# Two transfers per wide expert place, cut by tokens instead of by columns, in a two-layer hybrid trunk with a mixture of experts

## The diff under test

The two transfers of a wide place are cut otherwise. Before, one of them held columns 0 to 511 of all 128 token rows and the other columns 512 to 1023: 128 pieces of 2 KB each, and a step of 4 KB between them in DRAM. After, one holds token rows 0 to 63 whole and the other rows 64 to 127: 64 pieces of 4 KB each, which lie one behind the other in DRAM and on 64 partitions in SBUF. Bytes, number of transfers, queue, semaphores, counts and waits stay. Narrow places are untouched: their two transfers hold 64 pieces of 2 KB each.

```diff
                         src = x_rows[RANK_AT[p]][:, half * 512:(half + 1) * 512]
+                        part = slice(half * (CAP // 2), (half + 1) * (CAP // 2))
                         if p in WIDE_AT:
-                            act.dma_start(x_tok[n][:, half * 512:(half + 1) * 512], src).then_inc(x_tok_loaded[n], 16)
+                            act.dma_start(x_tok[n][part], x_rows[RANK_AT[p]][part]).then_inc(x_tok_loaded[n], 16)
                         else:
...
                         dst = y_rows[RANK_AT[p]][:, half * 512:(half + 1) * 512]
+                        part = slice(half * (CAP // 2), (half + 1) * (CAP // 2))
                         if p in WIDE_AT:
-                            act.dma_start(dst, y_tok[n][:, half * 512:(half + 1) * 512]).then_inc(y_tok_stored[n], 16)
+                            act.dma_start(y_rows[RANK_AT[p]][part], y_tok[n][part]).then_inc(y_tok_stored[n], 16)
                         else:
```

## The program it belongs to

```python
for i in range(DEPTH):                       # DEPTH = 2
    ...                                      # the mixer of the layer: RG-LRU and gated DeltaNet, or GLA
    hp = _rms_norm(xp, norm2_g[i]) * (1.0 + sc2p) + sh2p
    hs = _rms_norm(xs, norm2_g[i]) * (1.0 + sc2s) + sh2s
    xp = xp + g2p * _moe(hp, router_w, router_b, moe_w_gate[i], moe_w_up[i], moe_w_down[i])
    xs = xs + g2s * _moe(hs, router_w, router_b, moe_w_gate[i], moe_w_up[i], moe_w_down[i])

def _moe(h, router_w, router_b, w_gate, w_up, w_down):
    ...                                      # gates: the two experts of each token, and their weights
    hid = jax.nn.silu(jnp.einsum('btd,edf->btef', h, w_gate)) * jnp.einsum('btd,edf->btef', h, w_up)
    hid = hid * gates[..., None].astype(h.dtype)
    return jnp.einsum('btef,efd->btd', hid, w_down)
```

## Baseline

| | |
|---|---|
| time before, median of 3 runs | 1793.92 us (1790.57 to 1795.79) |
| the profiled execution: its own time, and its span | 1794.58 us, 1792.7 us |
| PE busy | 1569.7 us, 88% of the span |
| ACT busy | 471.9 us, 26% |
| DMA, whole program | 354.20 MB, mean 198 GB/s |
| wide loads (2 layers) | 16 transfers of 256 KB |
| wide stores (2 layers) | 24 transfers of 256 KB |

### Its profile

One profiled execution on the slowest core, in us unless ns is written; L12 is line 12 of the kernel. 1 busy time (PEld: TensorE's weight loads), 2 busy tenths in 40 slices (PEclk: granted clock), 3 DMA queues, 4 the chain that ended last, 5 costly groups with the idle time before them and its releaser, 6 DMA issues.

```text
span 1792.7 us, 19855 instructions
## 1 busy us (share of the span) xinstructions
PE 1569.7 (88%) x7352; PEld 931.4 (52%) x7352; DVE 525.9 (29%) x1292; ACT 471.9 (26%) x893; POOL 146.3 (8%) x188
## 2 busy tenths in 40 slices
PE   5798988979998897996999998499999879999974
PEld 3464566745556685545433333457776554333324
DVE  1657732335675232013000000263332330000002
ACT  1325532222454222022111111254331311111111
POOL 0000011200000111001000000103232010000001
PEclk8899966679998666997999999789999979999997
DMA  9121235232224463136699997600303557999962
GB/s 366 61 92 59 95 141 189 90 129 77 83 71 145 155 235 136 48 131 262 249 406 402 412 387 302 234 5 12 153 12 128 202 190 277 402 413 397 402 250 106
DMA packets 65334, 354.20 MB, mean 198 GB/s; under 512 B 7952, under 2 KB 8208, under 8 KB 28240
## 3 DMA queue, kind: packets, MB, share of 16 engines
q1 hardware_dynamic: 47888, 316.13, 45.0%
q10 hardware_dynamic: 13888, 24.13, 4.0%
q0 software_dynamic: 3456, 12.58, 1.9%
HBM read 331.30 MB, written 27.27 MB: 200 GB/s over the span
## 4 chain that ended last, share of the span: by engine, by line
PE 69%; DMA 10%; DVE 9%; ACT 5%; issue 4%; SPq 1%; ACTq 0%; POOL 0%; DVEq 0%; POOLq 0%
PE bank L721 9%; PE bank L962 8%; PE bank L980 5%; PE bank L1013 5%; PE bank L896 5%; DMA work<-ws 5%; DMA ring<-ws 4%; PE bank L1174 3%; PE bank L601 3%; PE bank L1025 3%; PE bank L1250 2%; PE bank L1185 2%; PE bank L607 2%; PE bank L950 2%; PE bank L826 1%
## 5 line engine op out<-in xcount | busy, mean ns | idle before, releaser
L721 PE MATMUL bank<-hT,ring 128*128 128x384 f32 x768 | 269.6, 509 | 16.6 <-issue 10.6
L721 PEld LDWEIGHTS bank<-hT,ring 128*128 128x128 f32 x768 | 150.5, 200 | 126.7 <-issue 26.8
L2195 DVE TENSOR_TENSOR work<-bank,work 128x512 f32<-128x512 f32 x12 | 8.3, 693 | 307.7 <-PE bank L962 307.7
L962 PE MATMUL bank<-work 128*128 128x512 f32 x192 | 91.5, 630 | 6.4 <-DMA work<-ws 6.1
L962 PE MATMUL bank<-ring,work 128*128 128x512 f32 x192 | 89.3, 618 | 8.5 <-DMA ring<-ws 8.5
L896 PE MATMUL bank<-mix,ring 128*128 128x384 f32 x256 | 85.0, 496 | 8.7 <-DVE mix L2065 8.7
L1174 PE MATMUL bank<-hT,ring 128*128 128x384 f32 x256 | 86.9, 500 | 2.0 <-ACT work L1579 1.4
L601 PE MATMUL bank<-ring,small 128*32 128x256 f32 x768 | 71.7, 529 | 18.1 <-DMA ring<-ws 18.1
L980 PE MATMUL bank<-work 128*64 128x512 f32 x320 | 75.5, 597 | 5.7 <-DMA work<-ws 5.7
L2197 DVE TENSOR_TENSOR work<-bank,work 64x512 f32<-64x512 f32 x20 | 13.7, 684 | 223.0 <-ACT work L1507 145.7
L896 PEld LDWEIGHTS bank<-mix,ring 128*128 128x128 f32 x256 | 49.6, 194 | 44.0 <-DVE mix L2065 9.3
(11 more groups left out here) (382 smaller groups left out, 2438.4 us busy)
## 6 DMA issues: line engine op xcount, KB each, us to landing
ring<-ws SPq DMA_DIRECT2D x192, 1024.0 KB, 8.9
work<-ws SPq DMA_DIRECT2D x96, 1024.0 KB, 14.0
y_slots<-work ACTq DMA_DIRECT2D x24, 256.0 KB, 5.9
x_slots<-s_gla SPq DMA_DIRECT2D x22, 256.0 KB, 6.9
work<-x_slots ACTq DMA_DIRECT2D x40, 128.0 KB, 6.8
y_slots<-work ACTq DMA_DIRECT2D x40, 128.0 KB, 7.7
work<-x_slots ACTq DMA_DIRECT2D x16, 256.0 KB, 8.0
work<-lruw_in ACTq DMA_DIRECT2D x8, 256.0 KB, 2.7
```

Source lines behind the costliest of these rows:

```text
L721: last = mm(bank[b % 2][:, 0:T], w[:, b % 2, k, :], hT[:, k, :], start=(k == 0), stop=(k == KD - 1))
L962: last = mm(bank[2 + kind][:], xg[p % 2][:, k, :], w[:, k % 4, :], start=(k == 0), stop=(k == KD - 1))
```

## Timing with the edit

New time over old: 1.0041, so close to no change.

The changed kernel takes 1799.64 us (median of 22 runs, 1794.53 to 1805.71), the kernel before in the same sessions 1793.4 us (22 runs). The ratio is 1.0041, 95% interval 1.0028 to 1.0054: slower by 0.41%, some 7 us, and outside the forecast range of 1786 to 1798. A ratio is not the quotient of the two medians and can differ from it by some 0.1%.

A forecast was written before the change was run, and what follows sets the result against it. The prediction took the expert stage from about 920 us to be bound by the DMA engines, before that by TensorE. It subtracted 1.5 us for engine time and charged nothing for issue: 1793.9 - 1.5 = 1792.4 us, range 1786 to 1798.

The forecast's parts named there:

- the limit: Expert stage from about 920 us, and again in the second layer: bound by DMA engines, so saved engine time shortens it.
- latency: Loads, issued four places ahead, read two ahead: some 30 us free against a longest landing of 11.2 us; nothing charged.
- the term for engine time per byte: Saturated stretches: 7.3 MB of wide transfers at the weight queue's rate would save 3.1 us; half estimated, 1.5 us.
- the way to the other side: ScalarE's queue: dearer 64-partition issues, 6.1 us, delay its next eviction, hence TensorE and weight slots; 1800 us; slower 0.13.

## Looking back

### Why the prediction was wrong

**The main cause.** The loads of the wide places, cut by tokens, land on 64 neighbouring partitions, and while they do the DMA engines move 318 GB/s instead of 416 at the same busy share of 1.02. The weight tiles, which set the pace there, come later, and the two expert stages together grow from 496.5 to 503.9 us, by 7.4 us. The measured loss is 0.41% of 1793.4 us, also 7.4 us (5.0 to 9.7 by its interval). With the loads alone cut by tokens the kernel takes 1802.08 us, where the kernel before, timed along with this run and the next three, took 1792.02; with the stores alone, 1791.89; with the wide loads as one transfer of 128 pieces of 4 KB on all partitions, 1792.39; with two loads of 64 such pieces on every second partition, 1793.39. So it is neither the stores, nor the issue, nor the size or number of the pieces, but the block of 64 neighbouring partitions that makes the loss.

**The step that failed.** The prediction booked a gain of 1.5 us of DMA engine time for larger pieces, and of DMA it priced only the engine time of the loads and stores themselves. It had no term for what the form of a load does to the weight packets beside it. That effect was the whole result: 8 KB weight packets took 408 ns on the mean beside the wide loads, instead of 314.

**Right: the limit.** The prediction said that from 920 us on the stage is bound by the DMA engines, so that their time counts in full. It does: a lower rate beside loads that nothing waits for came out as time. Of six loads in 8 us each, 6 x 8 x (416 - 318)/416 = 11.3 us of DMA time were lost, and 7.4 us came out. The first of the three in each layer falls where TensorE still sets the pace: in the first layer, ScalarE's SiLU comes 2.72 us later than before both ahead of that load (866.56 us against 863.84) and 18 us behind it (923.48 against 920.76). Without these two loads the product is 7.5 us. That fits the two layers, which grew by 3.8 and 3.6 us, but was not measured by itself.

**Right: latency.** The prediction charged nothing for the time to landing, since a load is issued two places, some 30 us, before it is read. The longest landing of a load went from 11.6 to 11.2 us, and in the profile no engine waited for a load.

**Wrong: the term for engine time per byte, by its sign.** The prediction took the difference between the mean rates of two queues (24.5 GB/s an engine for the weights, mostly in 8 KB packets, and 21.0 for ScalarE's queue, mostly in 2 KB) as a property of the size of a piece. The size is worth little: undisturbed, a piece of 4 KB takes 159 ns, two of 2 KB take 84 each (the packets' medians), or 5%; with all wide rows loaded in pieces of 4 KB on 128 partitions the kernel takes 1792.39 us, no difference from before. The mean of the queue was low because some of its packets waited: 2 KB in 84 ns are 24.4 GB/s, as good as the weight queue, while their mean was 96.5 ns. The prediction read waiting as a price of small pieces. In the change it took more of it: the loads' pieces of 4 KB had 229 ns on the mean in the stretches behind their issue, and 161 when they were spread over every second partition. A part of the waiting before belonged to the narrow loads, which already landed on 64 neighbouring partitions, the form into which the change brings the wide ones: with the narrow loads on all 128 the mean is 93.9 ns, the weight packets from 860 to 1120 and from 1480 to 1755 us take 316 ns on the mean instead of 324, and the kernel takes 1778.76 us instead of 1793.26.

**Wrong: the way to the other side.** The prediction named 1800 us, by the dearer issue of a 64-partition transfer, which would delay ScalarE's evictions. The time came out, the mechanism did not: the issues did get dearer (448 to 618 ns), but the kernel with the stores alone cut by tokens carries 24 such issues and the one with the loads by even and odd rows 16, and neither is slower beyond noise (ratio 1.0004, interval 0.9988 to 1.0020, and 1.0009, interval 0.9996 to 1.0023). That the time fell so near to 1800 us is luck.

**What was there to see.** The kernel before held both forms side by side: 411 to 423 GB/s behind its wide loads, 362 to 371 behind most of its narrow ones, at a busy share of 1.02 or a little above. The prediction looked at stretches of 60 to 80 us, which mix them; stretches of 6 to 8 us behind each form would have shown the sign.

The Trainium skill, in SBUF — State Buffer, "Door 1: The DMA port swizzle (why `[64,N]` ≈ `[32,N]`)", says that partitions 0 to 63 reach only 8 of the 16 SBUF ports through which DMA goes, and 64 to 127 the other 8. By its formula every second partition reaches all 16. By that rule the loads crowd half of the ports, on which weight packets then wait. The mean durations agree: weight packets took 408 ns beside the loads by tokens, 314 before, and 313 beside those by even and odd rows. But the rule doesn't tell of two things that the traces show. In the changed kernel none of the 545 weight packets that started 5 to 9 us after the first issue of a pair of wide loads took less than 340 ns; in the kernel before 966 of 969 did. So all are slowed, and not a half of them. And stores from the same partitions showed no loss. That it is a port which the packets wait for, no record here shows; why all weight packets wait stays open.

### What to carry to other kernels

Where DMA sets the pace, compare GB/s in short stretches behind each kind of transfer, at equal busy share: a busy DMA engine may be one that waits. There, give every load into SBUF all 128 partitions, or at least spread it over them, even if it is small and nothing waits for it: here its form set the speed of the loads beside it. Piece size from 2 to 4 KB, and the way in which a store is cut, didn't matter here.

### What the runs showed of the hardware

- A small load on 64 neighbouring partitions slows the loads on all partitions that run beside it. Two transfers of 256 KB in pieces of 4 KB: 318 GB/s, against 416 to 419 with the same bytes on all partitions. Two of 128 KB in pieces of 2 KB: some 362, against some 420.
- The DMA engines' busy share does not show this: it was 1.02 at 318 GB/s and at 416.
- Stores from 64 neighbouring partitions don't: with the wide stores in that form the two stages took 495.3 us, against 496.5. In the 6 us from some 1 us after the issue of each of the first layer's six wide stores, the mean was 402 GB/s in the changed kernel and 396 in the kernel before.
- A pair of wide loads in 64 pieces of 4 KB each, on every second partition, lands faster than the pair cut by columns did, with 128 pieces of 2 KB each: 8.3 to 9.5 us after the first issue against 10.4 to 11.9, at the same total rate.
- Of the pairs of wide loads in the stages, the two issues with 128 partitions cost ScalarE some 326 and 449 to 455 ns, those with 64 partitions, neighbouring or not, some 450 to 485 and 614 to 622.
